# Latent attention: cached values as four rows a partition, output weights by row blocks, and an earlier start for the first tile's squares

## What was changed

A page of cached values has 128 rows of 256 numbers. Before, row r of a page lies on partition r, so a page fills 128 partitions with 1 KB each. After, a page fills 32 partitions, with four successive rows (4 KB) on each, and the four pages of a unit lie below one another. The exponentials of a step are written in the matching order, with a stride. The output weights are read as two blocks of 128 full rows (4 KB a row) a part, in place of 256 columns of all eight blocks; so each part adds two of the eight terms to both halves of the output, with matmuls of 512 columns in place of 256. Both halves are complete after the fourth part only, and one lies in a bank that the queries use, for which TensorE waits on the copy of the queries. At the start the first tile's squares run ahead of the wait for the norms' rows and constants, and ScalarE issues its first loads behind the first root.

```diff
-            for i, page in enumerate(four_pages(engine, n)):
-                eng.dma_start(vals[:, n % RING, i, :], A["cache_ckv"][bass.ds(page, 1), :, :].rearrange("a p x -> p (a x)")).then_inc(vin[n % RING], 16)
+                eng.dma_start(vals[i * PAGE // JP:(i + 1) * PAGE // JP, n % RING, :, :].rearrange("p s x -> p (s x)"),
+                              A["cache_ckv"][bass.ds(page, 1), :, :].rearrange("a (p s) x -> (a p) (s x)", s=JP)).then_inc(vin[n % RING], 16)
...
-            eng.dma_start(w_out[:, n % 2, :, :], w_out_dram[:, :, n % 4 * OC:(n % 4 + 1) * OC]).then_inc(wo_in[n % 2], 16)
+            eng.dma_start(w_out[:, n % 2, :, :], w_out_dram[:, n % 4 * 2:(n % 4 + 1) * 2, :]).then_inc(wo_in[n % 2], 16)
...
-                    for k in range(KD):
-                        mm = mmul(bank[:, at, c % 2 * OC:(c % 2 + 1) * OC], mT[:, k, :], w_out[:, n % 2, k, :], start=k == 0, stop=k == KD - 1)
+                    for k in (2 * c, 2 * c + 1):
+                        for i in range(2):
+                            mm = mmul(bank[:, at[i], :], mT[:, k, :], w_out[:, n % 2, k % 2, i * 512:(i + 1) * 512], start=k == 0, stop=k == KD - 1)
...
                     if past >= 0:
-                        out_part(past, 0, 1)
-                        out_part(past, 1, 1)
+                        pe.wait_ge(q_kept, pos + 1)
+                        out_part(past, 0, (1, 3))
+                        out_part(past, 1, (1, 3))
...
-                    a_(pp[:, 0:w], bank[:, 6, 0:w], ACT.Exp, bias=ntop[:, u % 2:u % 2 + 1], scale=SM, accum_out=part[:, u % 2:u % 2 + 1]).then_inc(s_ex, 1)
+                    src, dst = bank[:, 6, 0:w], pp[:, 0:w]
+                    if j >= 0:
+                        src, dst = src.rearrange("p (x s) -> p x s", s=JP), dst.rearrange("p (s x) -> p x s", s=JP)
+                    a_(dst, src, ACT.Exp, bias=ntop[:, u % 2:u % 2 + 1], scale=SM, accum_out=part[:, u % 2:u % 2 + 1]).then_inc(s_ex, 1)
...
-                load_mix(0)
-                for n in range(2):
-                    load_out(act, n)
                 for pos, t in enumerate(ORDER):
                     if pos == 0:
                         roots(0)
+                        load_mix(0)
+                        for n in range(2):
+                            load_out(act, n)
...
-                dve.wait_ge(rows_in, 48)
...
                     for part in range(2):
                         squares(t, part)
+                    if pos == 0:
+                        dve.wait_ge(rows_in, 48)
...
-                        dve.wait_ge(o_prod, 4 * t + 2 * i + 2)
+                        dve.wait_ge(o_prod, 4 * t + 4)
```

More of the change, by code:

```diff
@@ L1105, in mla_layer @@
     OWN, LATE = 4, 3 * 4 * GB
-    OC = 256
     ORDER = [SAMP] + list(range(SAMP))
@@ L1146, in mla_layer @@
         mix, mT = sb("mix", [P, D]), sb("mT", [P, KD, P])
-        w_out = sb("w_out", [P, 2, KD, OC])
+        w_out = sb("w_out", [P, 2, 2, D])
         gain, shift = sb("gain", [P, D]), sb("shift", [P, D])
@@ L1409, in _ @@
                     if past >= 0:
-                        out_part(past, 2, 3)
-                        out_part(past, 3, 3)
+                        out_part(past, 2, (1, 3))
+                        out_part(past, 3, (1, 3))
                     pe.wait_ge(qt_kept, 2 * (pos + 1))
@@ L1455, in _ @@
                 for c in range(4):
-                    out_part(SAMP - 1, c, 1 + c // 2)
+                    out_part(SAMP - 1, c, (1, 2))
                 out_turn(SAMP, (6, 7))
                 for c in range(4):
-                    out_part(SAMP, c, 3 + c // 2)
+                    out_part(SAMP, c, (3, 4))
             @block.scalar
@@ L1719, in _ @@
                     dve.wait_ge(q_ok, pos + 1)
-                    ch(V.tensor_copy(q_s[:, :].rearrange("p (a x) -> p a x", a=2), bank[:, 2:4, 0:384]))
+                    V.tensor_copy(q_s[:, :].rearrange("p (a x) -> p a x", a=2), bank[:, 2:4, 0:384]).then_inc(q_kept, 1)
+                    dve.wait_ge(q_kept, pos + 1)
                     q3 = q_s[:, :].rearrange("p (h x) -> p h x", h=H)
```

## The computation

```python
cq, ckv = rms_norm(cq, q_norm), rms_norm(ckv, kv_norm)        # 384 and 256 columns
q = cq @ w_uq                                                 # 8 heads of 64 + 32
# prompt: causal attention over k = ckv @ w_uk, v = ckv @ w_uv
# sampled rows: attention over the cached pages, in latent form
q_lat = q_nope @ w_uk.T
pool = cache_ckv[page_table]                                  # 8 x 32 pages x 128 rows x 256
p = softmax((q_lat @ pool.T + q_rope @ cache_kpe.T) * SM)
o = (p @ pool) @ w_uv
h = concat(rwkv_out, o) @ w_out                               # 1024 x 1024
x = layer_norm(ALPHA * x + h)
```

## Baseline

| | value |
|---|---|
| time, median of 3 | 4289.06 us (4282.19 to 4293.8) |
| the profiled execution's own time | 4280.02 us |
| its span | 4278.3 us |
| granted TensorE clock, mean over the span | 0.921 |
| TensorE busy | 3727.1 us (87%) |
| VectorE, GpSimd, ScalarE busy | 2770.9, 1547.2, 999.3 us |
| the stage of the change | about 575 to 1085 us of the span |

### Its profile

One profiled execution on the slowest core, in us unless ns is written; L12 is line 12 of the kernel. 1 busy time (PEld: TensorE's weight loads), 2 busy tenths in 40 slices (PEclk: granted clock), 3 DMA queues, 4 the chain that ended last, 5 costly groups with the idle time before them and its releaser, 6 DMA issues. The chain is left out here.

```text
span 4278.3 us, 50827 instructions
## 1 busy us (share of the span) xinstructions
PE 3727.1 (87%) x17166; PEld 2789.9 (65%) x17166; DVE 2770.9 (65%) x6304; ACT 999.3 (23%) x2810; POOL 1547.2 (36%) x1332
## 2 busy tenths in 40 slices
PE   9789957777999999989989689958999899899986
PEld 4478844445777777767767445536777677677764
DVE  0155632322699988877767623355999988867777
ACT  0132202221122255521100112211222555311010
POOL 0021213331045466565545200000353656655553
PEclk9898977887999999989999899979999999899998
DMA  3100057786488899999999675414787999999996
GB/s 132 43 15 17 28 160 190 215 230 181 169 321 296 324 408 417 416 399 363 391 391 379 229 260 170 153 43 159 258 334 288 395 417 416 402 372 390 394 395 234
DMA packets 366299, 1154.25 MB, mean 270 GB/s; under 512 B 33602, under 2 KB 157139, under 8 KB 338074
## 3 DMA queue, kind: packets, MB, share of 16 engines
q0 software_dynamic: 159920, 570.80, 35.1%
q1 hardware_dynamic: 180330, 511.00, 32.9%
q10 hardware_dynamic: 25792, 69.21, 4.2%
HBM read 1084.85 MB, written 61.52 MB: 268 GB/s over the span
## 5 line engine op out<-in xcount | busy, mean ns | idle before, releaser
L2073 POOL DMA_INDIRECT peer_ru<-in_u_rows,peer_expert x512 | 806.2, 1575 | 1659.0 <-DVE peer_dot L2382 822.3
L2151 PE MATMUL peer_bank<-peer_xT,peer_u 128*128 128x288 f32 x4096 | 1027.2, 408 | 1.6 <-ACT x L2278 1.6
L2151 PEld LDWEIGHTS peer_bank<-peer_xT,peer_u 128*128 128x128 f32 x4096 | 771.6, 191 | 206.0 <-issue 3.3
L2372 DVE SCALAR_TENSOR_TENSOR y<-peer_rv,peer_weight,y 128x1024 f32<-128x1024 f32 x512 | 655.8, 1281 | 74.6 <-issue 44.0
L2382 DVE CUSTOM_DVE_ANT_0 peer_ru<-peer_ru,x 128x1024 f32<-128x1024 f32 x512 | 622.5, 1216 | 21.2 <-DMA peer_ru<-in_u_rows,peer_expert 20.9
L2081 POOL DMA_INDIRECT peer_rv<-in_v_rows,peer_expert x512 | 529.8, 1035 | 223.6 <-issue 145.1
L2202 PE MATMUL peer_bank<-peer_u 128*128 128x288 f32 x1408 | 367.0, 424 | 65.3 <-DMA peer_u<-in_v 65.3
L2202 PEld LDWEIGHTS peer_bank<-peer_u 128*128 128x128 f32 x1408 | 280.1, 200 | 150.3 <-DMA peer_u<-in_v 69.8
L2524 DVE TENSOR_TENSOR peer_hidden<-peer_hidden,peer_bank 128x288 f32<-128x288 f32 x496 | 220.5, 449 | 234.7 <-PE peer_bank L2202 233.7
L2224 ACT ACTIVATE peer_act_g<-peer_dot 128x1 f32<-128x1 f32 x512 | 103.5, 202 | 1151.3 <-DVE peer_dot L2382 1142.8
L2202 PE MATMUL peer_bank<-region 128*128 128x288 f32 x1408 | 345.0, 406 | 0.0
(11 more groups left out here) (529 smaller groups left out, 5029.7 us busy)
## 6 DMA issues: line engine op xcount, KB each, us to landing
peer_u<-in_uT SPq DMA_DIRECT2D x128, 1024.0 KB, 8.6
peer_u<-in_v SPq DMA_DIRECT2D x32, 2048.0 KB, 12.8
region<-in_v SPq DMA_DIRECT2D x32, 2048.0 KB, 13.2
mlstm_w_in<-in_w_in_o SPq DMA_DIRECT2D x30, 1792.0 KB, 7.2
mla_vals<-in_cache_ckv POOLq DMA_DIRECT2D x256, 128.0 KB, 5.7
peer_held<-in_wq SPq DMA_DIRECT2D x16, 2048.0 KB, 8.5
mla_keys<-in_keysT SPq DMA_DIRECT2D x176, 144.0 KB, 5.0
scratch_early<-peer_hidden ACTq DMA_DIRECT2D x44, 576.0 KB, 9.7
```

The lines of the kernel that those rows point to most:

```text
L2073: pool.indirect_dma_start(ru[:, n % U_ROWS, :], None, u_rows, bass.IndirectOffsetOnAxis(ap=expert[:, T, k:k + 1], axis=0)).then_inc(ru_in[ ...
L2151: mm = mmul(bank[:, UNIT_BANKS[i], 0:TD], u[:, h % URING, i % 2, k, :], xT[:, k, :], start=k == 0, stop=k == KD - 1)
L2372: V.scalar_tensor_tensor(out=y[:, T, :], in0=rv[:, n % V_ROWS, :], scalar=weight[:, n:n + 1], in1=y[:, T, :], op0=ALU.mult, op1=ALU.add).t ...
```

## On the chip

The edit cost 0.65% of the run time.

With the change the kernel took 4309.75 us (median of 5 runs, 4307.8 to 4324.38), before it 4286.34 us (median of 5, 4282.19 to 4293.8). The ratio is 1.0065 with a 95% interval of 1.0046 to 1.0084: slower by 0.65%, about 23 us. The profiled execution of after took 4324.38 us, the longest of the five, with a span of 4322.7 us. Why the layout of a later stage goes with that was not found.

What follows compares the result with a forecast made beforehand. The prediction took TensorE in the latent-attention stage to be held up by loads rather than arithmetic. It summed 27 us from loads plus 6 at the start minus 2 to 31 us, 4258 us, 8 times in 10 between 4236 and 4279.

Steps and rivals of the forecast that it cites:

- two other costs: Latent-attention stage: first residual add no longer hides, TensorE waits for the query copy; with strided exponentials about 2 us together.
- Values and output weights become packets of 4 KB in place of 1 KB: Latent-attention stage loads: longer packets at equal bytes, expected to raise the software queue's 17.6 GB/s an engine.
- At that rate the values cost about 33 us less: Latent-attention value loads: at 24.3 GB/s an engine, the span's rate without the stage, 33 us less of all 16 engines.
- The keys keep their form, but they share the engines, so their wait shrinks as well: Latent-attention key loads: TensorE's waits of 35.8 and 11.9 us for key pages would shrink; no separate size given.
- The weights about 12 us less: Latent-attention output-weight queue, at 19.0 GB/s an engine: at the faster rate about 12 us less of all 16 engines.
- About 6 us: Stage start: squares of about 2.5 us run inside VectorE's 13.48 us constants wait, weights start behind the root; gain about 6 us.
- The DMA engines are full in the head loops only: Latent-attention stage: engines not full between tiles, so only 60% of the 45 us saving gets through, 27 us.
- The way to the other side: Value pages on 32 partitions might land slower; 1.5 us in each of 16 steps, ending about 4305 us; slower had chance 0.06.
- the saving of 27 us: Latent-attention stage: the 60% let through of the 45 us expected from values and weights.

## Afterwards

### Why the prediction was wrong

The prediction was 4258 us, 31 us faster; measured were 4309.75 us, about 23 us slower, 1.0065 (1.0046 to 1.0084).

The main cause is where a page's load now lands. Before, a page of cached values lay on all 128 partitions; after, each load writes 32 neighbouring ones. The prediction's sum had no term for that: it gave the values a saving of 33 us of all 16 DMA engines, and they cost 26 us more. The values' queue is the software queue, and its engine time is its share of the 16 DMA engines times 16 times the 550 us of the stretch read; it was 1918 us before and 2332 us with the change. With the same 4 KB pieces on every fourth partition, so that each load reaches across all 128, it fell to 1830 us and the kernel took 1.0027 times the time of before. With 32 neighbours and the old 1 KB pieces, in the kernel before with only the exponentials reordered (at no cost, 668 ns), it took 1.0091 times (2473 us). With every second partition of one half it took 1.0080 times (2314 us). In the four kernels whose loads reach 32 partitions or one half the engine time is 2288 to 2473 us, in the four whose loads reach across all 128 it is 1830 to 1927 us. So the partitions that a single load reaches set the rate, and neither the size of the pieces nor whether they are neighbours.

The values share the 16 DMA engines with the keys and the weights, and a key load of unchanged form landed in 6.3 us in place of 5.0. TensorE's waits for the stage's loads grew from 71.3 to 108.8 us, in a stage that grew by 39.7 us in the profiled executions. With the values and the exponentials put back and all else of the change kept, these waits were 82.8 us; the 26.0 us between the two lie on keys and weights, and none on the values themselves (25.2 us there, 24.3 with the change). Narrow loads alone, in the kernel before, added 28.1 us on keys and weights and 19.9 us on the values. So most of what a slow load costs falls on the loads beside it. A further 7.7 us of the profiled difference lie ahead of the stage, at a lower granted clock (0.92 in place of 0.94 on the mean of the first 570 us); all four kernels with narrow loads show it, and its cause stays open.

The Trainium skill's page "SBUF — State Buffer", section "Door 1: The DMA port swizzle", says that DMA bandwidth depends on how many of SBUF's 16 ports the partitions of a transfer reach, and that partitions 0 to 31 and 0 to 63 reach the same 8. The runs agree in kind: 26.5% and 26.3% of the engines for 32 neighbours and for every second one of 64, against 20.8% across all 128. That ports are what lies behind it no run here shows.

The second cause is the exponentials' stride. The prediction put it, with two other costs, at 2 us together. One exponential took 1117 ns in place of 667, 7.2 us over 16 steps, and TensorE's wait for it grew from 18.9 to 26.0 us. With pieces on every fourth partition, taking the stride away brought 1.0027 (1.0011 to 1.0043) down to 0.9996 (0.9974 to 1.0017), a difference just at the edge of the noise. The two causes do not add up neatly, since both end in the same waits; the share of each in the 0.65% is not settled finer than that.

Step by step:

- "Values and output weights become packets of 4 KB in place of 1 KB" is the step that failed first. For the values it was wrong before any run: the row that the prediction quoted has 12400 packets for 33.83 MB, about 48 for each of 256 loads of 128 rows, so the software queue already put several rows of 1 KB into one packet. After the change it has the same 12400, and in both traces 8256 of them have 4096 bytes and the others 4. The Trainium skill's page "DMA: Bandwidth & Descriptors", section "SWDGE vs HWDGE vs iDMA", gives a packet of that queue as preferably at most 4096 bytes and at most 64 descriptors. The 4096 bytes in the trace agree with that. There was no packet to save.
- "At that rate the values cost about 33 us less": the rate of 24.3 GB/s an engine came from gathers of later stages, and the gap to the values' 17.6 was put down to the size of their packets, which was already the same. Across all partitions the same 4 KB pieces saved 1918 - 1830 = 88 us of engine time, 5.5 us of all 16; on 32 neighbours they cost 414 us more, 26 us of all 16.
- "The keys keep their form, but they share the engines, so their wait shrinks as well": they do share them, and so their waits grew, from 53.4 to 71.2 us.
- "The weights about 12 us less": the packets did fall from 15424 to 4672, but the queue's share went from 9.7% to 10.0% of 550 us. Beside values that land alike there is a saving: 10.0% against 11.3% with narrow loads (the latter with the weights put back alone), and 9.0% against 9.7% with loads across all 128 partitions, 7.2 and 3.9 us of all 16 engines. It did not show in the time: with the weights put back alone the kernel stayed at 1.0060 (1.0037 to 1.0083), where the whole change has 1.0065; some us either way are within these intervals.
- "About 6 us" at the start was right in size: 13.6 us in place of 19.9 from the last store to the first transposes (15.2 us with the values put back). No run shows it in the kernel's time: with the values and the exponentials put back and all else of the change kept, the kernel took 1.0004 times (0.9985 to 1.0024), with 11.5 us more of waits for loads behind the start. Why those waits grew is open.
- "The DMA engines are full in the head loops only", so that 60% of the saving gets through, was never put to the test, as there was no such saving.
- The way to the other side, that "a page now lands on 32 partitions" and each landing gets slower, named the right cause: a value page landed in 7.6 us in place of 5.7. Its path was not the measured one: TensorE waited for values 6 times, not in each of 16 steps, and of the 37.5 us that the waits for loads grew, 23.0 are on keys and weights. That its 4305 us lie near the measured 4309.75 is luck: 16 steps of 1.5 us are 24 us, which on top of 4258 give 4282; only with the saving of 27 us struck out as well does one come near 4305. Slower got a chance of 0.06, as the saving was believed from bytes a packet and the destination got no term in the sum.

### What to carry to other kernels

Before making a DMA's pieces longer, divide the queue's bytes by its packets: if they are large already, there is nothing to save. Keep each single load spread across all 128 partitions; where, as here, rows must lie several to a partition, put the pieces of one load on every n-th partition rather than on neighbours. Look for the cost of a slow load on all loads that share the engines, not on its own wait alone. And price what the new order costs its producer: here an exponential that writes single numbers with a stride took 1117 ns, and one that writes runs of 32 numbers 668 ns, as without reordering.

### What was not expected of the hardware

- A load to 32 neighbours and one to 32 partitions out of 64 of one half cost the same, 2332 and 2314 us of engine time; across all 128 partitions 1830 us. That the four loads of a unit went two to each half did not make up for it.
- ScalarE's exponential of 128x512 numbers from PSUM took 667 or 668 ns with a plain destination or one in runs of 32, and 1117 to 1154 ns (medians) when successive numbers lie 128 numbers apart, four at a time.
- A queue's packets can keep their number and size while each takes longer: the median packet of 4096 bytes took 221 ns before, 274 ns on 32 neighbours and 202 ns on every fourth partition.
